# Running up and down projections of an MLP alternately by token block

## The chip, the cores and the metric

One Trainium2 chip, all 8 cores, each with its own eighth of the batch (one prompt sequence of 2048 tokens and 64 sample tokens) and all the weights. The metric is the device time of the slowest core in microseconds.

## What is computed

One inference step of a two-layer decoder. Layer 0 mixes tokens by gated linear attention, layer 1 by a state-space recurrence (S5); each is followed by the same kind of MLP, and each sub-layer is wrapped in two RMS norms. Only the MLP is touched. Its part of the reference, for layer i:

```python
h = _rmsnorm(x, prm['g_pre_mlp'][i])
f = jnp.square(jax.nn.relu(h @ prm['w_up'][i])) @ prm['w_down'][i]
x = x + _rmsnorm(f, prm['g_post_mlp'][i])
```

x has 2112 rows of 1024 on each core; `w_up` is 1024 x 4096, `w_down` 4096 x 1024.

## The kernel before, in words

The program is written through a small scheduler class `Prog` (lines 38 to 144). `op` and `dma` append an instruction to the queue of one engine, and `_deps` (line 56) puts semaphore waits ahead of it, from the names in `reads` and `writes`: an instruction waits for the last writer of what it reads, and for the last writer and all readers of what it writes. Each engine then runs its queue strictly in the order in which the Python code emitted it. As every instruction is made in one helper, all have line 35 in the profile, so rows are told apart by their tiles.

`mlp_phase` (line 1045) runs twice, once for each layer. The tokens are cut in two ways: into 5 `blocks` (four of 512 tokens and one of 64, line 1064) and into 17 `tiles` (sixteen of 128 rows and one of 64, line 1063). The hidden dimension of 4096 is cut into 8 passes of 512 (`NBF`). A pass `b` has two parts:

- Up (lines 1091 to 1104): for every block, four groups `fc` of 8 matmuls fill one of two PSUM buffers `psu`; ACT takes the relu into one of two `ar`; DVE squares it into `aT[b % 2]`. In pass 0 the pre-norm of the next block is emitted ahead of each block (`pre_block`, line 1074): loads of `xt` on SP, squares and roots on ACT, scaling on DVE, transposes on PE, a copy to `hT` on ACT.
- Down (lines 1107 to 1122): for every tile, 8 matmuls with N = 512 fill one of two PSUM buffers `psd`; in pass 0 ACT copies it to the accumulator `facc`, later DVE adds it. In the last pass each tile is finished at once: `load` of `xt`, `postnorm_res` (ACT, DVE, and an addition on POOL into `xo`) and `store`.

`aT{b % 2}` is one name for all blocks, so the first down matmul waits for the last square of the pass.

The weights are loaded by POOL's DMA queue, with a cast from float32 to bfloat16. `wu` has two buffers, `wd` one. `load_wu` (line 1066) issues 8 DMAs and `load_wd` (line 1070) 4, and all DMAs of one call write the same name, so that each waits for the one before it. `load_wu(b + 2)` (line 1106) is emitted after the up part of pass b, and waits for its matmuls; `load_wd(b + 1)` (line 1124) is emitted after the down part, and waits for its matmuls. In POOL's queue the order of a pass is therefore: eight loads of wu, four of wd.

Of the kernel before, what the change touches and what calls it, by code (L numbers as in the profile page):

```python
# [13 lines left out]
AF = mybir.ActivationFunctionType  # L14
ALU = mybir.AluOpType
# [18 lines left out]
def I(method, *a, **k):  # L34
    return lambda e: getattr(e, method)(*a, **k)  # L35
# [622 lines left out]
def build(stage=99):  # L658
# [11 lines left out]
    with contextlib.ExitStack() as ges:  # L670
        P = Prog(nc, ges)
# [5 lines left out]
        def store(dst, src, sname, sem):  # L677
            P.dma("sp", I("dma_start", out=dst, in_=src), sem, reads=(sname if isinstance(sname, list) else [sname]))

        @contextlib.contextmanager  # L680
        def phase():
            with contextlib.ExitStack() as st:
                def sb(n, s, d):
                    uid[0] += 1
                    return st.enter_context(nc.sbuf_tensor(f"{n}_u{uid[0]}", s, d))

                def ps(n, s, d):
                    uid[0] += 1
                    return st.enter_context(nc.psum_tensor(f"{n}_u{uid[0]}", s, d))
                yield sb, ps  # L690
                P.barrier()
                if os.environ.get("K_MULTIBLOCK", "0") == "1":
                    P.flush()

        def mk_norm_env(sb, tag, nhn=2, ntmp=1):
            env = {"r": 0}
            env["junk"] = sb("junk" + tag, [128, D], F32)
            env["stat"] = sb("stat" + tag, [128, 4, 4], F32)
            env["eps"] = sb("eps" + tag, [128, 1], F32)
            env["hn"] = [sb(f"hn{tag}{i}", [128, D], BF16) for i in range(nhn)]  # L700
            env["tmps"] = [sb(f"ntmp{tag}{i}", [128, D], F32) for i in range(ntmp)]
            env["tk"] = 0
            env["ident"] = sb("ident" + tag, [128, 128], BF16)
            P.op("dve", I("memset", env["eps"][:], EPS), writes=["eps"])
            load(env["ident"][:], "ident", T["ident_bf"])
            return env
# [38 lines left out]
        def load_gain(sb, name, src_row):  # L745
            t = sb(name, [128, D], F32)
            load(t[:], name, src_row.partition_broadcast(128))
            return t
# [296 lines left out]
        def mlp_phase(layer, src_p, src_s, dst_p, dst_s):  # L1045
            NT = SEQ + NS
            NBF = FF // 512
            with phase() as (sb, ps):
                env = mk_norm_env(sb, "m", nhn=2, ntmp=2)
                gpre = load_gain(sb, "gpre", T["g_pre_mlp"][layer:layer + 1, :])  # L1050
                gpost = load_gain(sb, "gpost", T["g_post_mlp"][layer:layer + 1, :])
                hT = sb("hT", [128, 8, NT], BF16)
                facc = sb("facc", [128, 17, D], F32)
                aT = [sb(f"aT{i}", [128, 4, NT], BF16) for i in range(2)]
                wu = [sb(f"wu{i}", [128, 8, 512], BF16) for i in range(2)]
                wd = sb("wd", [128, 4, D], BF16)
                xt = [sb(f"xt{i}", [128, D], F32) for i in range(2)]
                xo = [sb(f"xo{i}", [128, D], F32) for i in range(2)]
                ar = [sb(f"ar{i}", [128, 512], BF16) for i in range(2)]
                psd = [ps(f"psd{i}", [128, D], F32) for i in range(2)]  # L1060
                psT = ps("psT", [128, 8, 128], BF16)
                psu = [ps(f"psu{i}", [128, 512], F32) for i in range(2)]
                tiles = [(src_p, dst_p, r, 128, r) for r in range(0, SEQ, 128)] + [(src_s, dst_s, 0, NS, SEQ)]
                blocks = [(t0, 512) for t0 in range(0, SEQ, 512)] + [(SEQ, NS)]

                def load_wu(b):
                    for kc in range(8):
                        load(wu[b % 2][:, kc, :], f"wu{b % 2}", T["w_up"][layer][kc * 128:(kc + 1) * 128, b * 512:(b + 1) * 512], eng="pool", sem=f"wu{b % 2}")

                def load_wd(b):  # L1070
                    for fc in range(4):
                        load(wd[:, fc, :], "wd", T["w_down"][layer][b * 512 + fc * 128:b * 512 + (fc + 1) * 128, :], eng="pool", sem="wd")

                def pre_block(bi_):
                    t0, n = blocks[bi_]
                    its = [tt for tt in tiles if t0 <= tt[4] < t0 + n]
                    for p0 in range(0, len(its), 2):
                        ks = []
                        for i_, (src, dst, r, m, col) in enumerate(its[p0:p0 + 2]):
                            load(xt[i_][0:m, :], f"xt{i_}", src[r:r + m, :], sem=f"xt{i_}")  # L1080
                            ks.append(prenorm_a(env, xt[i_][0:m, :], f"xt{i_}", m, gpre, "gpre"))
                        for i_, (src, dst, r, m, col) in enumerate(its[p0:p0 + 2]):
                            prenorm_b(env, ks[i_], psT, "psT/x", m, hT[:, :, col:col + m], f"hT{bi_}")

                load_wu(0)
                load_wd(0)
                load_wu(1)
                ku = 0
                for b in range(NBF):
                    a_b = aT[b % 2]  # L1090
                    for bi_, (t0, n) in enumerate(blocks):
                        if b == 0:
                            if bi_ == 0:
                                pre_block(0)
                            if bi_ + 1 < len(blocks):
                                pre_block(bi_ + 1)
                        for fc in range(4):
                            pu = psu[ku % 2]
                            a_ = ar[ku % 2]
                            P.op("pe", [I("matmul", pu[:, 0:n], lhsT=wu[b % 2][:, kc, fc * 128:(fc + 1) * 128], rhs=hT[:, kc, t0:t0 + n], start=(kc == 0), stop=(kc == 7)) for kc in range(8)],  # L1100
                                 reads=[f"wu{b % 2}", f"hT{bi_}"], writes=[f"psu{ku % 2}/x"])
                            P.op("act", I("activation", out=a_[:, 0:n], in_=pu[:, 0:n], func=AF.Relu), reads=[f"psu{ku % 2}/x"], writes=[f"ar{ku % 2}"])
                            P.op("dve", I("tensor_tensor", out=a_b[:, fc, t0:t0 + n], in0=a_[:, 0:n], in1=a_[:, 0:n], op=ALU.mult), reads=[f"ar{ku % 2}"], writes=[f"aT{b % 2}"])
                            ku += 1
                    if b + 2 < NBF:
                        load_wu(b + 2)
                    for i_, (src, dst, r, m, col) in enumerate(tiles):
                        pd = psd[i_ % 2]
                        fns = []
                        for half in range(2):  # L1110
                            for fc in range(4):
                                fns.append(I("matmul", pd[0:m, half * 512:(half + 1) * 512], lhsT=a_b[:, fc, col:col + m], rhs=wd[:, fc, half * 512:(half + 1) * 512], start=(fc == 0), stop=(fc == 3)))
                        P.op("pe", fns, reads=[f"aT{b % 2}", "wd"], writes=[f"psd{i_ % 2}/x"])
                        if b == 0:
                            P.op("act", I("copy", out=facc[0:m, i_, :], in_=pd[0:m, :]), reads=[f"psd{i_ % 2}/x"], writes=[f"f{i_}"])
                        else:
                            P.op("dve", I("tensor_tensor", out=facc[0:m, i_, :], in0=pd[0:m, :], in1=facc[0:m, i_, :], op=ALU.add), reads=[f"psd{i_ % 2}/x", f"f{i_}"], writes=[f"f{i_}"])
                        if b == NBF - 1:
                            xi = i_ % 2
                            load(xt[xi][0:m, :], f"xt{xi}", src[r:r + m, :], sem=f"xt{xi}")  # L1120
                            postnorm_res(env, facc[0:m, i_, :], f"f{i_}", m, gpost, "gpost", xt[xi][0:m, :], f"xt{xi}", xo[i_ % 2][0:m, :], f"xo{i_ % 2}", eng2="pool")
                            store(dst[r:r + m, :], xo[i_ % 2][0:m, :], f"xo{i_ % 2}", f"xo{i_ % 2}")
                    if b + 1 < NBF:
                        load_wd(b + 1)

# [16 lines left out]
        if stage == 2:  # L1142
            mlp_phase(0, T["xa_p"], T["xa_s"], T["yp"], T["ys"])
            return nc
# [52 lines left out]
```

How the kernel before makes its waits and increments, by code:

```python
                def body(eng):  # L130
                    for it in q[engname]:
                        if it[0] == "wait":
                            eng.wait_ge(sems[it[1]], it[2])
                        else:
                            ins = it[1](eng)
                            if it[2] is not None:
                                ins.then_inc(sems[it[2]], it[3])
```

## Time and profile before

| | us |
|---|---|
| two timed runs, slowest core | 4204.56 and 4248.73, median 4226.64 |
| the profiled execution | 4205.3 |
| its span on the slowest core | 4203.7 |
| spans of the eight cores | 4184.0 to 4203.7 |
| PE busy (share of the span) | 2411.7 (57%) |
| DVE busy | 1628.5 (39%) |
| ACT busy | 1188.0 (28%) |
| POOL busy | 622.0 (15%) |

Rows of the trace are in microseconds from the start of the span of the slowest core. PE is the matrix engine, PEld its weight loads; a row of the timeline merges like instructions that follow one another. "[1.05 <-DVE aT_u L35]" says how long the engine had been idle before, and whose end released it. The granted clock is the share of TensorE's full 2.4 GHz that it was given.

### The profile page before, as it was taken

How to read it: one execution, taken by the hardware profiler on the slowest of the kernel's cores; microseconds unless marked ns; L12 is line 12 of the kernel's file. 1: busy time of each engine (PE TensorE's matmuls, PEld its weight loads, DVE VectorE, ACT ScalarE, POOL GpSimd, SP SyncE). 2: the span in 40 equal slices, each digit the busy share in tenths (PEclk: the TensorE clock that was granted, in tenths of full speed). 3: DMA queues.
4: the chain of work that ended last, by engine and by line, in shares of the span. 5: the costliest groups of instructions: out<-in, count | busy, mean ns of one | idle time of the engine just before them, and what ended most of it. 6: DMA issues, size and time to landing. Idle time of an engine off the chain costs nothing.

```text
span 4203.7 us, 42696 instructions; the slowest of 8 cores (4184.0 to 4203.7 us)
## 1 busy us (share of the span) xinstructions
PE 2411.7 (57%) x11868; PEld 1099.3 (26%) x11868; DVE 1628.5 (39%) x2968; ACT 1188.0 (28%) x2191; POOL 622.0 (15%) x767
## 2 busy tenths in 40 slices
PE   1554554554554227999830346566555292799972
PEld 0222222222222113444310222222222141344430
DVE  0322332323332321444437622665667132144442
ACT  1343443443342024211210132222322163411121
POOL 0110110110010000111035100232223121010112
PEclk9676776676675558999965566555555596899995
DMA  6001001001001243222130031000000234322213
GB/s 113 9 25 30 10 21 31 10 21 30 10 21 49 85 129 70 36 36 36 36 137 15 6 96 53 1 1 1 1 1 1 51 125 121 66 32 34 38 43 128
DMA packets 96706, 184.77 MB, mean 44 GB/s; under 512 B 21296, under 2 KB 56128, under 8 KB 96192
## 3 DMA queue, kind: packets, MB, share of 16 engines
q1 hardware_dynamic: 63040, 133.76, 10.0%
q0 software_dynamic: 33440, 48.30, 8.1%
q8 instruction: 106, 1.74, 0.2%
q14 instruction: 120, 0.98, 0.1%
HBM read 186.23 MB, written 44.07 MB: 55 GB/s over the span
## 4 chain that ended last, share of the span: by engine, by line
PE 45%; DMA 14%; DVE 12%; ACT 12%; issue 11%; POOL 5%; SPq 1%; DVEq 1%; ACTq 0%; POOLq 0%
PE psu_u L35 17%; PE psd_u L35 10%; PE b_u L35 8%; DMA xt_u<-xa_p 6%; POOL xo_u L35 3%; PE bq_u L35 2%; ACT zT_u L35 2%; ACT L35 2%; PE bE_u L35 2%; DMA win_u<-gla_w_in 1%; PE psU_u L35 1%; DVE ogb_u L35 1%; ACT junkg_u L35 1%; PE psY_u L35 1%; DVE ssum_u L35 1%
## 5 line engine op out<-in xcount | busy, mean ns | idle before, releaser
L35 PE MATMUL psd_u<-wd_u,aT_u 128*128 128x512 bf16 (+1 forms) x2176 | 521.9, 401 | 111.6 <-DVE facc_u L35 93.8
L35 PE MATMUL psu_u<-hT_u,wu_u 128*128 128x512 bf16 (+1 forms) x2560 | 479.5, 348 | 20.2 <-ACT ar_u L35 20.2
L35 ACT ACTIVATE ar_u<-psu_u 128x512 bf16<-128x512 f32 (+1 forms) x320 | 165.5, 522 | 702.4 <-PE psu_u L35 688.4
L35 DVE TENSOR_TENSOR facc_u<-psd_u,facc_u 128x1024 f32<-128x1024 f32 (+1 forms) x238 | 291.2, 1223 | 135.6 <-PE psd_u L35 135.6
L35 PEld LDWEIGHTS psd_u<-wd_u,aT_u 128*128 128x128 bf16 (+1 forms) x2176 | 207.3, 102 | 419.6 <-issue 234.9
L35 PE MATMUL b_u<-win_u,hT_u 128*64 128x512 bf16 x1056 | 264.1, 409 | 61.8 <-ACT sr_u L35 58.8
L35 DVE TENSOR_TENSOR aT_u<-ar_u 128x512 bf16<-128x512 bf16 (+1 forms) x320 | 121.3, 379 | 455.9 <-ACT ar_u L35 452.9
L35 PEld LDWEIGHTS psu_u<-hT_u,wu_u 128*128 128x128 bf16 x2560 | 222.2, 99 | 279.1 <-issue 46.0
L35 ACT ACT_TABLE_LOAD x134 | 171.9, 1283 | 282.4 <-PE pgb_u L35 86.2
L35 PE MATMUL psu_u<-ufm_u,sel_u 128*128 128x256 bf16 x512 | 238.3, 627 | 9.0 <-DMA sel_u<-sel 9.0
L35 PE MATMUL b_u<-v_u,att_u 64*64 64x256 bf16 x132 | 48.7, 369 | 314.2 <-DVE att_u L35 255.1
L35 PEld LDWEIGHTS b_u<-win_u,hT_u 128*64 128x64 bf16 x1056 | 120.0, 118 | 203.4 <-issue 116.7
L35 POOL DMA_DIRECT2D wu_u<-w_up x128 | 67.6, 528 | 620.7 <-DMA wu_u<-w_up 363.2
L35 PE MATMUL psY_u<-U_u,W_u 128*128 128x256 bf16 x64 | 23.7, 370 | 231.3 <-ACT HfinP_u L35 203.7
L35 POOL TENSOR_TENSOR xo_u<-ntmpg_u,xr_u 128x1024 f32<-128x1024 f32 (+1 forms) x17 | 39.7, 2337 | 784.4 <-DVE ntmpg_u L35 784.4
L35 POOL TENSOR_TENSOR sr_u<-sr_u,ghead_u 64x512 bf16<-64x512 bf16 x66 | 76.0, 1152 | 519.6 <-ACT sr_u L35 512.6
L35 PE MATMUL bq_u<-identg_u,hng_u 64*128 64x64 bf16 x264 | 19.2, 234 | 189.2 <-DVE statg_u L35 130.0
L35 DVE SCALAR_TENSOR_TENSOR S_u<-S_u,decay_u,bE_u 128x256 f32<-128x256 f32 x128 | 61.5, 481 | 167.9 <-PE bE_u L35 156.6
L35 ACT CAST Sbf_u<-S_u 128x256 bf16<-128x256 f32 x128 | 51.7, 404 | 252.7 <-DVE att_u L35 205.2
L35 POOL COPY HA_u<-HB_u 128x4 f32<-128x4 f32 (+3 forms) x128 | 82.3, 662 | 273.3 <-DVE HB_u L35 270.5
L35 PE MATMUL b_u<-wout_u,oT_u 128*128 128x512 bf16 (+1 forms) x272 | 98.4, 541 | 28.9 <-ACT oT_u L35 28.9
L35 PE MATMUL psT_u<-identm_u,hnm_u 128*128 128x128 bf16 (+1 forms) x272 | 32.5, 295 | 142.3 <-DVE statm_u L35 96.5
(249 smaller groups left out, 3857.7 us busy)
## 6 DMA issues: line engine op xcount, KB each, us to landing
xt_u<-xa_p SPq DMA_DIRECT2D x96, 512.0 KB, 4.3
xa_p<-xo_u SPq DMA_DIRECT2D x48, 512.0 KB, 2.9
wu_u<-w_up POOLq DMA_DIRECT2D x128, 128.0 KB, 2.9
wd_u<-w_down POOLq DMA_DIRECT2D x64, 256.0 KB, 4.0
xt_u<-xp SPq DMA_DIRECT2D x32, 256.0 KB, 5.0
xr_u<-xp SPq DMA_DIRECT2D x16, 512.0 KB, 5.1
S_u<-sg SPq DMA_DIRECT2D x4, 2048.0 KB, 13.3
glas<-Sn_u SPq DMA_DIRECT2D x4, 2048.0 KB, 8.7
```

Of the source, the lines that this page charges most:

```text
L35: return lambda e: getattr(e, method)(*a, **k)
```

## The change

Up and down projection are made functions of one token block, `up_tb` and `down_tb`, and a pass runs them in turns: up 0, up 1, down 0, up 2, down 1, up 3, down 2, up 4, down 3, (load_wu), down 4, (load_wd). The squares get one name for each block, `aT{b % 2}_{bi_}`. In pass 0 the pre-norms of blocks 0 and 1 come first, and that of block `bi_ + 2` ahead of up block `bi_ + 1`, as before. `load_wu(b + 2)` is emitted ahead of down block 4, with the last up block's matmuls as what it waits for; `load_wd(b + 1)` after down block 4. The matmuls, buffers and loads themselves are the same. The diff, with the bodies of both functions cut to what changes in them:

```diff
-                for b in range(NBF):
+                def up_tb(b, bi_):
+                    t0, n = blocks[bi_]
                     a_b = aT[b % 2]
-                    for bi_, (t0, n) in enumerate(blocks):
-                        if b == 0:
-                            if bi_ == 0:
-                                pre_block(0)
-                            if bi_ + 1 < len(blocks):
-                                pre_block(bi_ + 1)
-                        for fc in range(4):
+                    for fc in range(4):
...
-                            P.op("dve", I("tensor_tensor", out=a_b[:, fc, t0:t0 + n], in0=a_[:, 0:n], in1=a_[:, 0:n], op=ALU.mult), reads=[f"ar{ku % 2}"], writes=[f"aT{b % 2}"])
+                        P.op("dve", I("tensor_tensor", out=a_b[:, fc, t0:t0 + n], in0=a_[:, 0:n], in1=a_[:, 0:n], op=ALU.mult), reads=[f"ar{k_}"], writes=[f"aT{b % 2}_{bi_}"])
...
-                    if b + 2 < NBF:
-                        load_wu(b + 2)
+                def down_tb(b, bi_):
+                    t0, n = blocks[bi_]
+                    a_b = aT[b % 2]
                     for i_, (src, dst, r, m, col) in enumerate(tiles):
+                        if not (t0 <= col < t0 + n):
+                            continue
                         pd = psd[i_ % 2]
...
-                        P.op("pe", fns, reads=[f"aT{b % 2}", "wd"], writes=[f"psd{i_ % 2}/x"])
+                        P.op("pe", fns, reads=[f"aT{b % 2}_{bi_}", "wd"], writes=[f"psd{i_ % 2}/x"])
...
+                nb_ = len(blocks)
+                for b in range(NBF):
+                    if b == 0:
+                        pre_block(0)
+                        pre_block(1)
+                    up_tb(b, 0)
+                    for bi_ in range(nb_):
+                        if b == 0 and bi_ + 2 < nb_:
+                            pre_block(bi_ + 2)
+                        if bi_ + 1 < nb_:
+                            up_tb(b, bi_ + 1)
+                        if bi_ == nb_ - 1 and b + 2 < NBF:
+                            load_wu(b + 2)
+                        down_tb(b, bi_)
                     if b + 1 < NBF:
                         load_wd(b + 1)
```

## Rows read from the trace of the kernel before

**Rows 1.** The page's 40 slices: busy tenths of PE, and granted TensorE clock in tenths
```profile
PE   1554554554554227999830346566555292799972
...
PEclk9676776676675558999965566555555596899995
```

**Rows 2.** Windows of layer 0's MLP: busy us of each engine, granted clock, DMA share, GB/s
```profile
1576.60:1650.30 73.70, 45.17 (x235) 21.79 (x232) 20.23 (x37) 32.03 (x56) 5.27 (x10) 0.73 0.36 84
...
1681.00:2049.70 368.70, 354.86 (x1778) 156.35 (x1778) 169.14 (x221) 63.05 (x121) 33.76 (x64) 1.00 0.23 32
...
2081.00:2204.00 123.00, 50.39 (x136) 15.95 (x136) 45.81 (x51) 24.54 (x51) 38.83 (x17) 0.66 0.38 135
```

**Rows 3.** Timeline of PE: start us, us, what, count, idle before and its releaser
```profile
1649.89 0.39 PE L35 MATMUL psu_u<-hT_u,wu_u 128*128 128x64 bf16 x8 [0.45 <-ACT ar_u L35]
...
1680.98 28.03 PE L35 MATMUL psu_u<-hT_u,wu_u 128*128 128x512 bf16 x136
...
1710.90 0.39 PE L35 MATMUL psu_u<-hT_u,wu_u 128*128 128x64 bf16 x8 [0.30 <-ACT ar_u L35]
...
1712.35 29.80 PE L35 MATMUL psd_u<-wd_u,aT_u 128*128 128x512 bf16 x136 [1.05 <-DVE aT_u L35]
...
2081.05 5.36 PE L35 MATMUL psd_u<-wd_u,aT_u 128*128 128x512 bf16 x24 [1.05 <-DVE aT_u L35]
...
3630.20 0.39 PE L35 MATMUL psu_u<-hT_u,wu_u 128*128 128x64 bf16 x8 [0.45 <-ACT ar_u L35]
...
4063.97 5.36 PE L35 MATMUL psd_u<-wd_u,aT_u 128*128 128x512 bf16 x24 [1.13 <-DVE aT_u L35]
```

**Rows 4.** Timeline of POOL, same columns: DMA issues of the weights
```profile
1573.66 0.53 POOL L35 DMA_DIRECT2D wd_u<-w_down  x1 [6.28 <-DMA wd_u<-w_down]
...
1711.84 0.53 POOL L35 DMA_DIRECT2D wu_u<-w_up  x1 [16.21 <-PE psu_u L35]
...
1736.10 0.53 POOL L35 DMA_DIRECT2D wu_u<-w_up  x1 [2.96 <-DMA wu_u<-w_up]
...
1742.68 0.53 POOL L35 DMA_DIRECT2D wd_u<-w_down  x1 [6.05 <-PE psd_u L35]
...
3554.34 0.53 POOL L35 DMA_DIRECT2D wu_u<-w_up  x1 [5.99 <-DMA wu_u<-w_up]
...
3554.86 0.54 POOL L35 DMA_DIRECT2D wd_u<-w_down  x1
...
3559.96 0.53 POOL L35 DMA_DIRECT2D wd_u<-w_down  x1 [4.56 <-DMA wd_u<-w_down]
```

**Rows 5.** Waits of layer 0, 1681 to 2049: us in total, times, longest
```profile
POOL wu_u L35 <- DMA wu_u<-w_up: 102.8, 35, 3.6
...
POOL wd_u L35 <- DMA wd_u<-w_down: 72.0, 18, 4.5
```

**Rows 6.** The page's DMA issues: KB each, median us from issue to landing
```profile
wu_u<-w_up POOLq DMA_DIRECT2D x128, 128.0 KB, 2.9
...
wd_u<-w_down POOLq DMA_DIRECT2D x64, 256.0 KB, 4.0
```

**Rows 7.** Timeline of PE and ACT in pass 0, columns as in rows 3
```profile
1576.63 9.56 PE L35 MATMUL psu_u<-hT_u,wu_u 128*128 128x512 bf16 x32
...
3583.07 8.16 PE L35 MATMUL psu_u<-hT_u,wu_u 128*128 128x512 bf16 x32
...
1610.84 0.60 ACT L35 ACTIVATE ar_u<-psu_u 128x512 bf16<-128x512 f32 x1 [0.85 <-PE psu_u L35]
...
1611.33 1.05 ACT L35 ACTIVATE junkm_u<-xt_u 128x1024 f32<-128x1024 f32 x1
```

**Rows 8.** Chain that ended last, layer 0's last pass: start us, us, what
```profile
2120.82 0.32 SPq L35
...
2121.24 4.00 DMA xt_u<-xa_p
...
2125.50 2.34 POOL xo_u L35
```

More of the change, by code:

```diff
@@ L1087, in mlp_phase @@
                 load_wu(1)
-                ku = 0
-                for b in range(NBF):
+                ku = [0]
+                def up_tb(b, bi_):
+                    t0, n = blocks[bi_]
                     a_b = aT[b % 2]
-                    for bi_, (t0, n) in enumerate(blocks):
-                        if b == 0:
-                            if bi_ == 0:
-                                pre_block(0)
-                            if bi_ + 1 < len(blocks):
-                                pre_block(bi_ + 1)
-                        for fc in range(4):
[L1098 to L1102, printed above, removed]
-                            P.op("dve", I("tensor_tensor", out=a_b[:, fc, t0:t0 + n], in0=a_[:, 0:n], in1=a_[:, 0:n], op=ALU.mult), reads=[f"ar{ku % 2}"], writes=[f"aT{b % 2}"])
-                            ku += 1
-                    if b + 2 < NBF:
-                        load_wu(b + 2)
@@ new lines, in up_tb @@
+                    for fc in range(4):
+                        k_ = ku[0] % 2
+                        pu, a_ = psu[k_], ar[k_]
+                        P.op("pe", [I("matmul", pu[:, 0:n], lhsT=wu[b % 2][:, kc, fc * 128:(fc + 1) * 128], rhs=hT[:, kc, t0:t0 + n], start=(kc == 0), stop=(kc == 7)) for kc in range(8)],
+                             reads=[f"wu{b % 2}", f"hT{bi_}"], writes=[f"psu{k_}/x"])
+                        P.op("act", I("activation", out=a_[:, 0:n], in_=pu[:, 0:n], func=AF.Relu), reads=[f"psu{k_}/x"], writes=[f"ar{k_}"])
+                        P.op("dve", I("tensor_tensor", out=a_b[:, fc, t0:t0 + n], in0=a_[:, 0:n], in1=a_[:, 0:n], op=ALU.mult), reads=[f"ar{k_}"], writes=[f"aT{b % 2}_{bi_}"])
+                        ku[0] += 1
```

## The prediction

> **What bounds the kernel now.** I read the 40 slices first. PE is nearly full in two stretches only, the two MLP layers, and there the granted clock is at its top [rows 1]. The change lies in these two, so the rest of the span (gated linear attention, S5) is left alone. Next come the windows of one MLP layer. Passes 1 to 6 over the hidden blocks (1681 to 2049.7) have PE busy 354.9 of 368.7 us at a granted clock of 1.00, that is 2.4 GHz. Pass 0 (1576.6 to 1650.3) has 45.2 of 73.7 at 0.73, the last (2081 to 2204) 50.4 of 123 at 0.66 [rows 2]. So PE bounds the middle, and other things bound the ends.
>
> The timeline of PE prices one middle pass. The down projections of passes 1 and 7 start at 1712.35 and 2081.05, so a pass takes 368.7/6 = 61.45 us. A down projection of 17 tiles takes 29.80: 1.75 a tile, 7.0 for a token block of four tiles. The up projection's 136 matmuls take 28.03, of which about 0.4 is the first group of the small block: 27.6 for 16 groups, 6.9 a token block. The small block's four groups end at 1711.29, 2.7 after the wide ones, and 1.05 more passes before the down projection starts [rows 3].
>
> The last pass is bounded elsewhere: the chain goes store issue, load of xt, POOL addition, store issue. From the store at 2120.82 to the end of the next addition at 2127.84 are 7.0 us a tile [rows 8], against 1.75 on PE.
>
> The POOL timeline gives the fourth chain, which costs nothing now. POOL issues the weight loads, and each load of one buffer waits for the one before, because the helper marks the whole buffer as written. For wu there are 35 such waits of 102.8 us, 2.94 each, and with the issue of 0.53 that is 3.47 a load; for wd 18 of 72.0, so 4.0 + 0.53 = 4.53 a load [rows 4, 5]. The eight wu loads of a pass start 0.55 after the end of the up projection (1711.84) and the eighth is issued at 1736.10. wd has one buffer, so its four loads wait for the down projection: the first goes out at 1742.68, 0.53 after PE's end at 1742.15. They need 4 x 4.53 = 18.1 us, under an up projection of 28.
>
> **The change, part by part.** *The inner wait.* The down projection of a block now runs one up block after its squares were written. The 1.05 us before each down projection goes, and the small block's groups find both psu buffers free: I take 1.6 for it (four groups of 0.39) in place of 2.7, bounds 1.6 and 2.7. A pass of pure PE work is then 4 x 6.9 + 4 x 7.0 + 1.75 + 1.6 = 59.0, a gain of 2.5 if nothing else is late. ACT and DVE are no limit: 63 and 169 us busy of 368.7 [rows 2], and their work per pass is the same.
>
> *The cover of the weight loads.* This is the large term. load_wu(b+2) still starts when PE has finished the last up block, but only down block 3 and the one sample tile follow in that pass: 7.0 + 1.75 = 8.75 us, where 30 followed before. load_wd(b+1) still stands behind the eight wu loads in POOL's queue, and down block 0 of the next pass, which needs all of wd, comes after only two up blocks. Count from the end of the last up block, U:
> - PE arrives at down block 0 of the next pass at U + 8.75 + 13.8 = U + 22.6.
> - POOL issues the first wu load at U + 0.55, the eighth 7 x 3.47 = 24.3 later. The first wd load follows directly: after an eighth wu load at 3554.34 it was issued at 3554.86, 0.52 later. wd is free by then (U + 9.3). Such a first wd load took 0.53 + 4.56 = 5.1 until the next could go, and 6.81 in the other layer, both beside activation loads [rows 4]; 4.53 is the lower end, 6.81 the upper, and I take 5.1. Three more make 13.6. In all 0.55 + 24.3 + 0.52 + 5.1 + 13.6 = 44.0.
> - PE waits 44.0 - 22.6 = 21.4 us.
>
> *The restart.* After such a wait PE begins at the lower clock. No row has an idle of 21 us between two runs of these matmuls; the nearest are the up blocks of pass 0, each after a stretch in which PE made only transposes. Six blocks of 32 matmuls start so; they take 8.16 to 9.56 (mean 8.71) in place of 6.9 [rows 7]. I take 1.8 us a restart, bounds 1.2 and 2.7.
>
> *The loop.* From wd's arrival to the next U, PE has down 0, up 2, down 1, up 3, down 2, up 4: 3 x 7.0 + 2 x 6.9 + 1.6 + 1.8 = 38.2. A pass becomes 44.0 + 38.2 = 82.2 in place of 61.45, six times a layer.
>
> *Before pass 7* no wu load is left (b = 6). wd is asked for 0.53 after the down projection and lands 18.1 later, at U + 8.75 + 18.6 = U + 27.4; PE waits 4.8.
>
> *Pass 0.* Three down blocks now run before U. They could hide in the gaps in which PE waits for normalisation. I give them no cover: ACT takes the square of the next block directly after the last relu of an up block (1610.84, then 1611.33 [rows 7]), and ACT's copies of the inserted down block now stand between. So each adds 7.0 and the difference of a copy to a relu, some 0.4; with 1.1 saved in the small block U(0) comes 3 x 7.4 - 1.1 = 21.1 later. The lower bound is -1.1, were all hidden. wd of pass 0 is there: its second load goes out at 1573.66, two more follow, and the first down block starts past 1610.
>
> *The last pass.* Up blocks 2 to 4 of pass 7 (15.4 us) now lie inside the 7.0 us chain of 17 tiles. POOL has two tiles of slack there (two ntmp buffers), 14 us, against 6.9 of an up block, or 13.8 at half clock; so they cost nothing, and 15.4 a layer if that cover fails. The first tile starts cold: 1.7. The chain itself stays, as SP's queue has the same order.
>
> *Sum.* From U(0) to down block 0 of pass 7: 6 x 82.2 + 27.4 = 520.6. Before: 1650.28 to 2081.05 = 430.8, and 3630.59 to 4063.97 = 433.4 in the other layer [rows 3]. So 89.8 and 87.2 more; with 21.1 + 1.7 each, 112.6 + 110.0 = 222.6. The profiled execution took 4205.3 us (span 4203.7): 4205.3 + 222.6 = 4428 us, or +5.3%. It stands at the lower of the two timed runs (4204.56 and 4248.73, median 4226.64), and my number is for runs like it.
>
> *A rule on the loads.* Here the landing medians are 2.9 us for a wu load (128 KB) and 4.0 for a wd load (256 KB) [rows 6]: twice the bytes, 1.4 times the time. The Trainium skill (DMA: Bandwidth & Descriptors, Anatomy of one DMA — SWDGE (gpsimd) path) has a fixed 2.0 us per transfer, most of it the wait for completion, plus bytes over 436 GB/s. That speaks against a change that shortens the cover of twelve loads of which each waits for the one before. By its figures the loads would land in 2.3 and 2.6 us, the chain would be an estimated 33 us in place of 44.0, and the kernel would end near 4290, still slower. The trace has durations for the same transfers, so they stand.
>
> **The rivals.**
> *A: the loads keep their cover*, and the change brings what it is arranged for. A pass is 59.0, U(0) to down 7 is 6 x 59.0 + 22.6 = 376.6, that is 54 to 57 us less; with +21.1 in pass 0 some 34 less a layer, 4137 us (-1.6%); with pass 0's down blocks hidden too, 4093. This is faster than before. It decides where the twelve loads take under 22.6 us, 1.9 a load. For it: DMA engines are busy only 23% of passes 1 to 6 [rows 2]. Against it: the loads wait for one another, not for bandwidth, and the mean interval is 3.47 us for wu and 4.53 for wd [rows 4, 5].
> *B: only wd's own refill counts*, because the wu loads ahead of it get out of its way. The wait is 4.8 in each pass, a pass 27.4 + 38.2 = 65.6, and the sum 6 x 65.6 + 27.4 = 421.0: 10 to 12 less, 21.1 and 1.7 more, 4228 us (+0.5%). Against it: one queue, in order, and the first row after an eighth wu load is the wd load.
> *C: the clock stays down for longer* than the rows show, say for all of the 7.0 us of down block 0 at half rate: 7.0 in place of 1.8 at 14 restarts, 4501 us. For it: the waits are longer than any in the rows.
>
> **How the numbers follow.** The forecast 0.88, C 0.05, B 0.04, A 0.03. The forecast's terms move it by -7 to +20 (first wd load), -8 to +13 (restart), up to +15 (small block) and +31 (last pass), and down by up to 44 (pass 0 hidden). Together 4375 to 4480, which leaves out A, B and C. A measurement of this kernel can tell about 2% from no change. Slower by that has the forecast and C, 0.93; within it fall B and most of A, 0.05; faster is A with pass 0 hidden, 0.02.
>
> **What would show it.** Right: wd's first issue follows the eighth wu issue by half a microsecond, and POOL no longer waits for PE there; PE waits about 21 us on wd before down block 0 in passes 1 to 6 and about 5 before pass 7, so twelve long waits and two short ones; passes of 82 us; the granted clock of the middle stretch falls below 1.00; the last pass keeps its 7 us a tile. Wrong: down block 0 with no wait on a DMA, passes near 59 or 66, or a b = 0 stretch that hardly grows.

## The result, and the profile after

| | before | after |
|---|---|---|
| median of all runs, us | 4207.96 (10 runs) | 4450.24 (11 runs) |
| ratio, with its 95% interval | | 1.0549 (1.0512 to 1.0587) |
| the profiled execution / its span | 4205.3 / 4203.7 | 4444.69 / 4443.2 |
| spans of the eight cores | 4184.0 to 4203.7 | 4423.0 to 4443.2 |

The kernel became 5.5% slower. In some executions of any of these kernels one die runs at a lower clock and the time is some per cent longer; the ratios here leave those out, the medians do not.

In the 40 slices of the page of after, the two MLP stretches, where PE stood at 9 with the clock at 9 [rows 1], now show PE at 6 to 8 and the clock mostly at 8:

```profile
PE   1555465455533267677730466656652747867773
...
PEclk8676677567655578888865575555555867788886
```

The windows show where the time went. Columns: stretch, length, busy us and count of PE, PEld, DVE, ACT and POOL, granted clock, DMA share, GB/s. First comes layer 0: pass 0 up to the end of its last up block U(0), then U(0) to the first down block of pass 7, then the last pass; the other two are short stretches of layer 1.

```profile
1574.70:1666.80 92.10, 63.21 (x333) 30.70 (x331) 19.92 (x36) 43.90 (x68) 5.39 (x11) 0.82 0.30 69
1666.80:2187.20 520.40, 385.86 (x1881) 169.79 (x1880) 173.44 (x232) 72.91 (x135) 40.09 (x76) 0.88 0.19 27
2187.20:2316.50 129.30, 58.69 (x232) 23.28 (x232) 53.30 (x63) 29.51 (x63) 40.73 (x17) 0.71 0.37 130
3822.70:3856.00 33.30, 33.30 (x128) 13.81 (x127) 13.20 (x16) 4.78 (x8) 0.00 (x0) 0.81 0.00 0
3913.00:3941.00 28.00, 28.00 (x132) 12.31 (x130) 13.19 (x16) 4.78 (x8) 0.00 (x0) 1.00 0.00 1
```

The second row has 385.9 us of PE work in 520.4 us. So 134.5 us of that stretch PE stood idle, where before it stood idle for 14 of 369 [rows 2]. What it waited for stands in the waits of the same stretch (us in total, times, longest):

```profile
PE psd_u L35 <- DMA wd_u<-w_down: 127.8, 6, 22.2
...
POOL wd_u L35 <- PE psd_u L35: 51.4, 1, 51.4
```

Six waits on the load of wd make 127.8 of the 134.5 us; the wait ahead of pass 7, at the very end of the stretch, makes 4.0 more. POOL waited for PE ahead of a wd load only once in the stretch, where that wait came in every pass before ([rows 4], 6.05 us). The timeline of PE puts each wait in its place; the columns are those of [rows 3]:

```profile
1606.43 7.07 PE L35 MATMUL psd_u<-wd_u,aT_u 128*128 128x512 bf16 x32
...
1710.57 8.61 PE L35 MATMUL psd_u<-wd_u,aT_u 128*128 128x512 bf16 x32 [21.15 <-DMA wd_u<-w_down]
1719.01 7.07 PE L35 MATMUL psu_u<-hT_u,wu_u 128*128 128x512 bf16 x32
...
1792.24 8.69 PE L35 MATMUL psd_u<-wd_u,aT_u 128*128 128x512 bf16 x32 [21.17 <-DMA wd_u<-w_down]
...
2121.89 9.36 PE L35 MATMUL psd_u<-wd_u,aT_u 128*128 128x512 bf16 x32 [20.29 <-DMA wd_u<-w_down]
...
2187.18 7.03 PE L35 MATMUL psd_u<-wd_u,aT_u 128*128 128x512 bf16 x24 [4.04 <-DMA wd_u<-w_down]
...
3813.25 9.65 PE L35 MATMUL psd_u<-wd_u,aT_u 128*128 128x512 bf16 x32 [16.94 <-DMA wd_u<-w_down]
3822.73 8.58 PE L35 MATMUL psu_u<-hT_u,wu_u 128*128 128x512 bf16 x32
...
3904.25 9.06 PE L35 MATMUL psd_u<-wd_u,aT_u 128*128 128x512 bf16 x32 [18.58 <-DMA wd_u<-w_down]
3913.15 7.07 PE L35 MATMUL psu_u<-hT_u,wu_u 128*128 128x512 bf16 x32
```

Three things are to be seen. Down block 0 waits 20 to 22 us in passes 1 to 6 and 4.0 before pass 7 (the rows of 3813 and 3904 are layer 1, where the wait is also shorter; the part on the prediction comes back to them). After each long wait its 32 matmuls take 8.6 to 10.0 us, where the next 32 take 7.07: the granted clock was 0.59 in the wait from 1689.4 to 1710.5, 0.83 in the block behind it (1710.6 to 1719.0), and 1.00 from there to 1746.6. And the passes start 81.67 us apart at first, (2121.89 − 1710.57)/5 = 82.26 in the mean, in place of 61.45.

Who makes PE wait is seen in the timeline of POOL in pass 0, beside [rows 4]:

```profile
1667.29 0.53 POOL L35 DMA_DIRECT2D wu_u<-w_up  x1 [53.64 <-PE psu_u L35]
...
1691.57 0.53 POOL L35 DMA_DIRECT2D wu_u<-w_up  x1 [2.94 <-DMA wu_u<-w_up]
1692.13 0.53 POOL L35 DMA_DIRECT2D wd_u<-w_down  x1
1697.24 0.53 POOL L35 DMA_DIRECT2D wd_u<-w_down  x1 [4.59 <-DMA wd_u<-w_down]
...
1706.45 0.53 POOL L35 DMA_DIRECT2D wd_u<-w_down  x1 [4.03 <-DMA wd_u<-w_down]
```

The eight wu loads go out from 1667.29 to 1691.57, 3.47 us apart. wd had been free since about 1675, yet its first load is issued at 1692.13, right behind them, and its fourth at 1706.45. That one lands at 1710.5, and PE starts at 1710.57. The loads themselves are what they were [rows 6]:

```profile
wu_u<-w_up POOLq DMA_DIRECT2D x128, 128.0 KB, 3.0
wd_u<-w_down POOLq DMA_DIRECT2D x64, 256.0 KB, 4.0
```

The last pass keeps its 7.1 us a tile (store issue to the end of the next addition) by the same chain as before [rows 8]:

```profile
2264.20 0.32 SPq L35
...
2264.61 4.09 DMA xt_u<-xa_p
...
2268.96 2.34 POOL xo_u L35
```

By parts, with the stretches of the prediction:

| us more than before | predicted | layer 0 | layer 1 |
|---|---|---|---|
| pass 0: first up block to U(0) | 21.1 | 92.0 − 73.6 = 18.4 | 100.8 − 71.5 = 29.3 |
| U(0) to down block 0 of pass 7 | 89.8 / 87.2 | 520.4 − 430.8 = 89.6 | 532.3 − 433.4 = 98.9 |
| the last pass | 1.7 | 1.4 | 2.4 |
| sum | 112.6 / 110.0 | 109.4 | 130.6 |

The two sums make 240.0; the spans differ by 239.5.

### The profile page after: what moved, and what is told of

It reads as the page before. It is cut to its first block, busy times and chain, and to the rows that moved or that the text cites. A ratio compares the mean times of both kernels' runs of the same rounds, so it can differ in the third digit from the quotient of the medians.

```text
span 4443.2 us, 42408 instructions; the slowest of 8 cores (4423.0 to 4443.2 us)
## 1 busy us (share of the span) xinstructions
PE 2448.1 (55%) x11868; PEld 1117.2 (25%) x11868; DVE 1631.8 (37%) x2968; ACT 1188.2 (27%) x2191; POOL 622.5 (14%) x767
## 4 chain that ended last, share of the span: by engine, by line
PE 39%; DMA 22%; issue 12%; DVE 11%; ACT 11%; POOL 4%; SPq 1%; DVEq 0%; ACTq 0%; POOLq 0%
PE psu_u L35 11%; PE psd_u L35 8%; PE b_u L35 8%; DMA wu_u<-w_up 6%; DMA wd_u<-w_down 5%; DMA xt_u<-xa_p 3%; POOL xo_u L35 2%; PE bq_u L35 2%; ACT L35 2%; ACT zT_u L35 2%; PE bE_u L35 1%; PE psU_u L35 1%; DMA win_u<-gla_w_in 1%; PE pgb_u L35 1%; DVE ogb_u L35 1%
## 5 line engine op out<-in xcount | busy, mean ns | idle before, releaser
L35 PE MATMUL psd_u<-wd_u,aT_u 128*128 128x512 bf16 (+1 forms) x2176 | 540.3, 409 | 290.5 <-DMA wd_u<-w_down 258.5
L35 PE MATMUL psu_u<-hT_u,wu_u 128*128 128x512 bf16 (+1 forms) x2560 | 503.9, 358 | 51.9 <-ACT ar_u L35 51.9
L35 PEld LDWEIGHTS psd_u<-wd_u,aT_u 128*128 128x128 bf16 (+1 forms) x2176 | 217.1, 104 | 598.1 <-issue 425.3
L35 POOL TENSOR_TENSOR sr_u<-sr_u,ghead_u 64x512 bf16<-64x512 bf16 x66 | 76.1, 1152 | 520.4 <-ACT sr_u L35 513.4
L35 PE MATMUL bq_u<-hT_u,win_u 128*128 128x256 bf16 (+2 forms) x648 | 87.9, 303 | 44.3 <-DMA win_u<-gla_w_in 36.5
```

## The experiments

The theory: the twelve loads of a pass go one after another through POOL's queue, and their 44 us no longer fit under the 22.6 us of work that PE still has before it needs wd. One rival explanation is that running up and down blocks in turns is slow in itself (clock, PSUM buffers, ACT in the way). Another is that the loads are slow for want of bandwidth, so that they would be late in any order. Each kernel below was compared with the kernel before.

### 1 and 2. Fewer loads ahead of wd

The changed kernel with wd's loads first, and with wd between the two halves of wu's:

```diff
-                        if bi_ == nb_ - 1 and b + 2 < NBF:
-                            load_wu(b + 2)
...
                     if b + 1 < NBF:
                         load_wd(b + 1)
+                    if b + 2 < NBF:
+                        load_wu(b + 2)
```

```diff
-                            load_wu(b + 2)
+                            load_wu(b + 2, 0, 4)
...
                     if b + 1 < NBF:
                         load_wd(b + 1)
+                    if b + 2 < NBF:
+                        load_wu(b + 2, 4, 8)
```

> load_wd(b+1) is issued ahead of load_wu(b+2). Theory (POOL's load chain sets the pace, and of it the eight wu loads ahead of wd): wd is asked for 0.5 us after down block 4 and lands 18.1 later, as it does now ahead of pass 7 only; PE waits 4 to 5 us in each of passes 1 to 7 in place of 21, so 12 x 17 = about 200 us less than the changed kernel, 4235 to 4245 us, near the kernel before. Rival (the finer turns of up and down on PE are what costs, whatever the queue does): no change from the changed kernel, 4430 to 4450.

> Four wu loads, then the four of wd, then the other four of wu. Theory: the first wd load goes out at U + 0.55 + 3 x 3.47 + 0.52 = U + 11.5, the last lands at U + 30.2, PE is there at U + 22.6: waits of 7.6 us in place of 21.4, 12 x 13.8 = 166 us less than the changed kernel, about 4275 us, between e1_wd_first and the changed kernel and in proportion to the loads ahead of wd. Rival (only whether wd is first counts, or the queue does not count): equal to one of the two, 4240 or 4440.

Measured: 4238.51 us, ratio 1.0072 (1.0048 to 1.0096), and 4278.35 us, ratio 1.0157 (1.0123 to 1.0190). Both came out as the theory had it. One down block 0 of each, from the timeline of PE, first of wd first, then of wd after four:

```profile
1760.79 8.77 PE L35 MATMUL psd_u<-wd_u,aT_u 128*128 128x512 bf16 x32 [4.81 <-DMA wd_u<-w_down]
```

```profile
1777.63 9.28 PE L35 MATMUL psd_u<-wd_u,aT_u 128*128 128x512 bf16 x32 [7.86 <-DMA wd_u<-w_down]
```

With 0, 4 and 8 wu loads ahead the mean pass of layer 0 is 65.7, 69.3 and 82.3 us and the wait 3.4 to 5.3, 7.1 to 9.2 and 20.3 to 22.2 us. From 4 to 8 the pass grows by 13.0; four loads at 3.47 are 13.9. From 0 to 4 it grows by 3.6 only, because wd isn't free until 9.3 us after U, and the first of the wu loads run in that time anyway. So the price is that of the queue ahead of wd, load by load, and it is the theory's. The first of the two kernels is what rival B described (a pass of 65.6 us there). The matmuls are the same in number and order in all three, so running them in turns isn't what costs 20 us.

### 3. A second buffer for wd

wd is loaded a whole pass ahead. To make room the squares keep one buffer:

```diff
-                aT = [sb(f"aT{i}", [128, 4, NT], BF16) for i in range(2)]
+                aT = [sb("aT0", [128, 4, NT], BF16)] * 2
...
-                wd = sb("wd", [128, 4, D], BF16)
+                wd = [sb(f"wd{i}", [128, 4, D], BF16) for i in range(2)]
...
-                    if b + 1 < NBF:
-                        load_wd(b + 1)
+                    if b + 2 < NBF:
+                        load_wd(b + 2)
```

> wd gets a second buffer and is loaded a pass ahead; aT keeps one buffer to make room (its old readers are done four blocks earlier). Theory: the twelve loads of a pass take 46 us one after another and have the whole pass of 59 us; no wait on wd, a granted clock of 1.00 in passes 1 to 7, a pass of 59 us; 4125 to 4150 us, 1.5% under the kernel before. Rival (turns on PE cost): passes above 61.45, not faster than 4205.

Measured: 4145.16 us, ratio 0.9860 (0.9816 to 0.9904). No wait on wd is left. Timeline of PE, the first down blocks of passes 1 and 6, and then the window of the middle passes of layer 0:

```profile
1691.97 7.17 PE L35 MATMUL psd_u<-wd_u,aT_u 128*128 128x512 bf16 x32
...
1986.78 7.25 PE L35 MATMUL psd_u<-wd_u,aT_u 128*128 128x512 bf16 x32
```

```profile
1691.90:2044.00 352.10, 347.46 (x1736) 156.73 (x1768) 169.33 (x221) 62.10 (x119) 34.84 (x66) 1.00 0.25 34
```

PE is busy for 347.5 of 352.1 us at a granted clock of 1.00, and a pass takes (1986.78 − 1691.97)/5 = 59.0 us in the mean. This is rival A made real: a pass of 59.0 and 4137 us were its prices, and this kernel's profiled execution took 4140.7. So the interleave does what it is arranged for, 2.5 us a pass less than 61.45, once wd is there.

### 4. The same order and buffers, loads that don't wait for one another

The changed kernel, but each load writes a name of its own and has a semaphore of its own; the readers wait for all of them:

```diff
-                        load(wu[b % 2][:, kc, :], f"wu{b % 2}", ...
+                        load(wu[b % 2][:, kc, :], f"wu{b % 2}_{kc}", ...
...
-                        load(wd[:, fc, :], "wd", ...
+                        load(wd[:, fc, :], f"wd_{fc}", ...
```

> Each load has a name and semaphore of its own, so that no load waits for another; one wd buffer and the order stay. Theory (the loads are late because each waits for the one before): wu's eight are out at U + 4.8, wd's four follow PE's end of down block 4 at U + 9.3; as the loads keep the DMA engines busy 14 us of a pass now, all have landed near U + 20, PE is there at U + 22.6: no wait or a short one, 4125 to 4180 us. Rival (transfers are bound by bandwidth or by POOL, not by waiting for one another): the wait stays above 10 us, over 4300 us.

Measured: 4164.23 us, ratio 0.9891 (0.9867 to 0.9915). POOL issues the eight and the four each in one go:

```profile
1678.87 4.23 POOL L35 DMA_DIRECT2D wu_u<-w_up  x8 [133.72 <-PE psu_u L35]
1687.62 2.12 POOL L35 DMA_DIRECT2D wd_u<-w_down  x4 [4.52 <-PE psd_u L35]
```

```profile
1700.83 7.09 PE L35 MATMUL psd_u<-wd_u,aT_u 128*128 128x512 bf16 x32
...
1995.51 7.09 PE L35 MATMUL psd_u<-wd_u,aT_u 128*128 128x512 bf16 x32
```

The first rows are POOL's timeline, the second PE's, in passes 1 and 6: down block 0 has no wait, and a pass takes (1995.51 − 1700.83)/5 = 58.9 us in the mean. wd still has one buffer and still stands behind eight wu loads. So the price isn't one of bandwidth: the order and the single buffer cost time only together with a third thing, that each load waits for the one before. A single load took longer to land (5.9 us for wd, 6.4 for wu in the median, against 4.0 and 3.0), but they overlap. This kernel is some 20 us slower than that with two buffers, with passes of the same length; experiment 6 shows where these may come from.

### 5. PE kept busy through the wait

The changed kernel with matmuls that nobody reads, into a spare PSUM bank, ahead of down block 0: 92 in passes 1 to 6, 16 in pass 7.

```diff
+                        if bi_ == 0 and b > 0:
+                            P.op("pe", [I("matmul", psx[:, :], lhsT=wu[b % 2][:, 0, 0:128], rhs=hT[:, 0, 0:512], start=True, stop=True) for _ in range(92 if b < NBF - 1 else 16)],
+                                 reads=[f"wu{b % 2}", "hT0"], writes=["psx/x"])
```

> The changed kernel with 92 matmuls (16 in pass 7) ahead of down block 0, which write a PSUM bank that nobody reads: 92 x 0.216 = 19.9 us, inside the wait of 20 to 22. They leave the wait's end where it is and change only what PE did before it. Theory (down block 0 takes 8.6 to 10.0 us in place of 6.92 because the granted clock fell during the wait): it takes 6.9 to 7.1 in passes 1 to 7, 12 x 2.2 = 26 us less than the changed kernel, 4405 to 4425 us. Rival (the block is slow because wd has only just landed, or by the order of its matmuls): it stays at 8.6 or more and the time at 4430 to 4450.

Measured: 4433.93 us, ratio 1.0497 (1.0420 to 1.0574), a median above the band expected. The interval overlaps that of the changed kernel, so the time alone doesn't settle it. The rows do, for the price of one restart:

```profile
1718.12 7.09 PE L35 MATMUL psd_u<-wd_u,aT_u 128*128 128x512 bf16 x32 [1.68 <-DMA wd_u<-w_down]
...
1776.94 20.02 PE L35 MATMUL psx_u<-hT_u,wu_u 128*128 128x512 bf16 x92
1796.79 7.09 PE L35 MATMUL psd_u<-wd_u,aT_u 128*128 128x512 bf16 x32
```

Behind 20 us of matmuls in place of 20 us of nothing, the 32 matmuls of down block 0 take 7.09 us; in the changed kernel they take 8.6 to 10.0. The granted clock is 1.00 in the spare matmuls and in the block behind them. The work is the same, and PE's activity ahead of it is what differs. That wd had only just landed isn't the reason: in the first row it had, and the block took 7.09 us too. A pass of layer 0 was 78.7 us here in the mean, 3.6 less than in the changed kernel: more than the restart of 2.0, since the loads also came somewhat quicker (21 waits of POOL for a wd load made 82.9 us, and 89.1 there). Why they did is open.

### 6. The kernel before, with loads that don't wait

The edit of experiment 4 in the kernel before, to see whether the loads had been hidden there.

> The kernel before with loads that don't wait for one another, as in e4_loads_at_once. Theory (there the load chain lay under 30 us of work on either side): nothing gained in passes 1 to 7, passes stay at 61.4 us; at the start of a layer twelve loads at once compete with the loads of xt, up to 9 us later a layer, so 4200 to 4225 us. Rival (loads at once are worth time in themselves, which is why e4_loads_at_once fell under the kernel before): 4140 to 4180 us.

Measured: 4227.62 us, ratio 1.0051 (1.0031 to 1.0071): no gain, a little over the band expected. No pass became shorter: most stay at 61.5 us, two in layer 0 took 62.8 and 63.2. So before the change the chain of loads cost nothing. Part of the small loss sits at the start of a layer, where the timeline of ACT shows its first square waiting for xt; first this kernel, then the kernel before:

```profile
1551.69 1.06 ACT L35 ACTIVATE junkm_u<-xt_u 128x1024 f32<-128x1024 f32 x1 [22.10 <-DMA xt_u<-xa_p]
```

```profile
1543.25 1.06 ACT L35 ACTIVATE junkm_u<-xt_u 128x1024 f32<-128x1024 f32 x1 [17.21 <-DMA xt_u<-xa_p]
```

All weight loads now go out at once, beside the loads of xt. Of the 8.4 us between the two rows 3.5 stood before the loads began: SP issues the first xt at 1538.33 here and at 1534.78 in the kernel before. From its issue to the square are 13.4 us here and 8.5 there, so the burst delays it by 4.9 us. The later loads of xt are late as well, and from the first weight load to the first up block of layer 0 are 52.1 us in place of 42.7. In experiment 4 that up block starts at 1586.7, 12 us later than in the changed kernel, which speaks for the same cause.

### 7. The kernel before, with one name for each block of squares

Only the names change, not the order:

```diff
-                            P.op("dve", ..., reads=[f"ar{ku % 2}"], writes=[f"aT{b % 2}"])
+                            P.op("dve", ..., reads=[f"ar{ku % 2}"], writes=[f"aT{b % 2}_{bi_}"])
...
-                        P.op("pe", fns, reads=[f"aT{b % 2}", "wd"], writes=[f"psd{i_ % 2}/x"])
+                        P.op("pe", fns, reads=[f"aT{b % 2}_{min(col // 512, 4)}", "wd"], writes=[f"psd{i_ % 2}/x"])
```

> The kernel before, order unchanged, with one name for the squares of each block, so that the first down matmul no longer waits for the last square of the pass. Theory: of the 2.5 us that a pass without load waits gains, the wait of 1.05 us is this one: 16 x 1.05 = 17 us less, about 4190 us, a ratio of 0.996. Rival (PE meets the next wait at once, that on a PSUM buffer or on the small block's relu): within 3 us of before.

Measured: 4186.61 us, ratio 0.9946 (0.9899 to 0.9993). Timeline of PE:

```profile
1707.53 0.39 PE L35 MATMUL psu_u<-hT_u,wu_u 128*128 128x64 bf16 x8 [0.45 <-ACT ar_u L35]
1707.76 29.84 PE L35 MATMUL psd_u<-wd_u,aT_u 128*128 128x512 bf16 x136
...
1767.70 29.84 PE L35 MATMUL psd_u<-wd_u,aT_u 128*128 128x512 bf16 x136
```

The down projection follows the small block with no wait, where it waited 1.05 us [rows 3]. These two rows lie 59.94 us apart, and the mean of the six passes of layer 0 is 60.0. So 1.4 of the 2.5 us that the interleave can bring come from the name alone, with no load moved.

### 8. The last pass

From [rows 8] a store stands ahead of the next load of xt in SP's queue, and this chain sets the 7 us a tile. The kernel of experiment 3 and, by itself, the kernel before were given the load of the next tile's xt ahead of the store:

```diff
-                            load(xt[xi][0:m, :], f"xt{xi}", src[r:r + m, :], sem=f"xt{xi}")
+                            if i_ == 0:
+                                load_x(0)
                             postnorm_res(...)
+                            if i_ + 1 < len(tiles):
+                                load_x(i_ + 1)
                             store(...)
```

> e3_two_wd, and in the last pass the load of xt for the next tile stands ahead of the store of this one in SP's queue. Theory (the last pass is bound by store, load, addition one after another, 7.0 us a tile, and turns on PE gave nothing there): the chain breaks and DVE (1.2 + 1.3 us) with ACT between sets about 4.5 us a tile: 17 x 2.5 x 2 = 85 us less than e3_two_wd, 4045 to 4075 us, 3 to 4% under the kernel before. Rival (the POOL addition or the store sets the 7.0 us): 4130 to 4145 us.

> The same kernel as e8_two_wd_xt_ahead, whose interval was too wide for a verdict. Theory: 4060 to 4085 us, ratio 0.965 to 0.972. Rival (its first run was a lucky one): above 4110 us.

> The kernel before with only the load of xt moved ahead of the store in SP's queue. Theory (the last pass's chain of store, load and addition is a matter of its own, not touched by the change): 17 tiles at 4.5 us in place of 7.0, 43 us a layer, about 4120 us, ratio 0.98; the gain of e8_two_wd_xt_ahead over e3_two_wd is then the same size. Rival (the shorter chain only helps where up blocks lie between the tiles): within 20 us of before.

Measured, with the second buffer: 4110.81 us, ratio 0.9772 (0.9649 to 0.9895), and repeated 4090.49 us, ratio 0.9722 (0.9656 to 0.9789), both with medians above the bands expected; the kernel before with this edit alone: 4126.01 us, ratio 0.9780 (0.9747 to 0.9814), as expected. POOL's additions in the last pass of layer 0, first of the former, then of the latter:

```profile
2079.39 2.35 POOL L35 TENSOR_TENSOR xo_u<-ntmpm_u,xt_u 128x1024 f32<-128x1024 f32 x1 [2.14 <-DVE ntmpm_u L35]
...
2088.36 2.35 POOL L35 TENSOR_TENSOR xo_u<-ntmpm_u,xt_u 128x1024 f32<-128x1024 f32 x1 [2.13 <-DVE aT_u L35]
2099.02 2.35 POOL L35 TENSOR_TENSOR xo_u<-ntmpm_u,xt_u 128x1024 f32<-128x1024 f32 x1 [8.32 <-DVE ntmpm_u L35]
```

```profile
2110.24 2.35 POOL L35 TENSOR_TENSOR xo_u<-ntmpm_u,xt_u 128x1024 f32<-128x1024 f32 x1 [2.13 <-DVE ntmpm_u L35]
2114.73 2.35 POOL L35 TENSOR_TENSOR xo_u<-ntmpm_u,xt_u 128x1024 f32<-128x1024 f32 x1 [2.14 <-DVE ntmpm_u L35]
```

A tile takes 4.49 us in place of 7.0. In the interleaved order an up block lies between two groups of four tiles, and the step there is 10.7 us. This is one reason why the gain over experiment 3 stays under the 85 us expected: by the profiled executions (4140.73, then 4073.13 and 4082.62) it is 68 and 58 us, and the steps longer than 4.49 make 15 us in layer 0 of the first run. This version beats both kernels, by 2.8% in the repeated run, but most of that belongs to the last pass and not to the change: the kernel before gets 2.2% from it alone, and the two intervals overlap.

### 9. The last pass in the old order

The kernel of experiment 8 with pass 7 as before: all up blocks, then all down blocks.

> e8_two_wd_xt_ahead with pass 7 in the old order, all up blocks and then all down blocks. In e8's trace each up block among the last tiles opens a gap of 6 us in the POOL additions, as its relus and squares stand behind those of the tiles on ACT and DVE: pass 7 there takes 110 us, in the old order 28 + 2 + 17 x 4.5 = 106. Theory: 4 us a layer less, 8 us in all. Rival (the turns still hide the up blocks): up to 15 us a layer more.

Measured: 4127.69 us (4080.46 to 4211.29), too scattered for a ratio; inconclusive by time, though its lowest two, 4080.46 and 4085.46, lie among those of experiment 8 (from 4073.13). In the traces pass 7 of layer 0 takes 111.2 us from its first up block to the end of the last addition, and 110.0 and 110.4 in the two runs of experiment 8. The steps of 10.7 us are gone, but the additions start later by as much:

```profile
2071.73 2.35 POOL L35 TENSOR_TENSOR xo_u<-ntmpm_u,xt_u 128x1024 f32<-128x1024 f32 x1 [63.46 <-DVE ntmpm_u L35]
2076.14 2.35 POOL L35 TENSOR_TENSOR xo_u<-ntmpm_u,xt_u 128x1024 f32<-128x1024 f32 x1 [2.06 <-DVE ntmpm_u L35]
2080.91 2.35 POOL L35 TENSOR_TENSOR xo_u<-ntmpm_u,xt_u 128x1024 f32<-128x1024 f32 x1 [2.42 <-DMA xt_u<-xa_p]
```

No gain shows, where 4 us a layer had been expected.

## Why the prediction was right

The direction, the mechanism and most sizes held: 4428 us forecast, with 4375 to 4480 around it, and 4450.24 measured. By its steps:

- **The chain of loads** (44.0 us after U): measured 43.8 for pass 1 of layer 0 (the fourth wd load has landed when PE starts at 1710.57; U was 1666.75), and 43.0 to 44.9, in the mean 44.0, over passes 1 to 6. Experiments 1 to 4 show that this is the cause, and [rows 4, 5] had its two intervals. The first wd load took 5.1 us there, the value chosen from the one row that had it, and 4.6 to 6.1, in the mean 5.3, over the six passes.
- **The wait before down block 0** (21.4): 20.3 to 22.2 in layer 0. Before pass 7 (4.8): 4.0 and 4.2.
- **The pass** (82.2): 82.26 in layer 0. U(0) to down block 0 of pass 7 (520.6): 520.4.
- **The restart** (1.8): after the wait the six blocks of layer 0 take 9.10 us in the mean where the others take 7.09, so 2.0 more. The mean lies within the bounds of 1.2 and 2.7; the longest block (10.01) was 2.9 over. The prediction's 1.8 is a little lucky: it set how long a row lasts (8.71) against the distance from block to block (6.9), which is 0.2 shorter than a row; like against like the blocks of pass 0 [rows 7] gave 1.6. The loop came out right all the same (38.3 us for 38.2), since the 7.0 taken for a down block was 6.92. Experiment 5 shows that PE's idleness is what sets this price.
- **The small block** (1.6 for 2.7): 1.5 in layer 0.
- **Pass 0** (21.1, with no cover for three down blocks): 18.4 in layer 0, between the slowest cores of the two traces; core against core it is 18.5 to 22.7. ACT, with the last relu of block 1 done, makes four copies of the down block first and only then the next square, as assumed: that square starts 7.7 us after the start of the relu (1606.80, then 1614.50), where 0.5 lay between them before [rows 7]. The 2.7 us that the 18.4 lacks stand elsewhere: the first three up blocks of pass 0 took 24.8 us together and 27.5 in the trace before (9.56, 9.02 and 8.95). In the first of them the granted clock was 0.86 against 0.74 before; what made that difference was not tried.
- **The last pass** (1.7, 7 us a tile kept): 1.4, and 7.1 a tile [rows 8]. The cover of the up blocks by the two buffers held there.
- **What the sum left out**: layer 1 cost 130.6 us in place of 110.0. The prediction knew two prices for a block, at full clock and behind a wait, and none for a clock that stays between. From about 3703 to 3904 in layer 1 the granted clock on this core was 0.81 in most of PE's work: the window 3822.7 to 3856 shows it, and 32 matmuls take 8.58 us there, 7.07 in the last row. Three down blocks of pass 0 and one pass of 91.0 us (3813.25 to 3904.25) lie in it. The loop's 38.2 us of PE work are stretched, the chain of loads hangs behind it, and the wait shrinks only to 18.6. Against layer 0 pass 0 cost 10.9 us more and the stretch from U(0) to down block 0 of pass 7 cost 9.3 more; that one pass is 8.7 longer than the 82.26 of layer 0. The other cores of the same trace tell what the rest of the sum is worth. On cores 2 to 5, where in passes 1 to 6 of layer 1 only the block behind the wait took longer than 7.3 us, layer 1 from its first up block to down block 0 of pass 7 grew by 107.0, 107.9, 110.6 and 114.8 us, each against the same core before; the prediction had 21.1 + 87.2 = 108.3. On cores 0, 1, 6 and 7, which show blocks of 8.58 us, it grew by 127 to 131. In layer 0 the eight cores grew by 105.1 to 115.6, in the mean 110.5, for 21.1 + 89.8 = 110.9. So up to pass 7 the sum holds within 7 us on every core where that clock is absent. What put the clock there was not tried.

The sentence on the Trainium skill's rule (DMA: Bandwidth & Descriptors, Anatomy of one DMA — SWDGE (gpsimd) path) came out on the side of the trace: by its figures the landings would be an estimated 2.3 and 2.6 us and the kernel near 4290, and the loads kept 3.0 and 4.0. Its other point, that most of a load's fixed time is the wait for completion, agrees with experiment 4, where twelve loads that don't wait for one another fit under the 22 us that twelve in a row overran by 21; no trace here parts that wait from the transfer.

Of the rivals, A and B became experiments 3 and 1 and met their prices (passes of 59.0 and 65.7 against 59.0 and 65.6); neither was the changed kernel. C, with the clock down for all of down block 0, would have shown 32 matmuls of 14 us; the longest was 10.0.

## What to carry to other kernels

A transfer that costs nothing has a budget: the work that lies between its earliest issue and its first use. When a change brings the use nearer, count the whole queue ahead of that transfer, each wait between its loads included, against what is left of the budget; here it was 44 us against 22.6, where the kernel before had a whole pass of 61. And split a dependency's name before reordering for it: here the name alone brought 1.4 of the 2.5 us a pass that the reordering could.

## What the hardware showed beyond that

The granted clock also stood between the two levels of 1.2 and 2.4 GHz. In the changed kernel it was 0.81 in most of PE's work from about 3703 to 3904 on core 7, and core 6 has the same 8.58 us for 32 matmuls there (at 3818.59); on cores 0 and 1 it came at about 4055 and stayed to the end of the passes. On cores 2 to 5 no block of passes 1 to 6 of layer 1 but that behind the wait took more than 7.3 us. On core 7 it began in pass 0, among the gaps there, and ended at the restart behind the wait of 18.58 us. From the timeline of PE of the changed kernel, first core 1, then core 2 at the same time:

```profile
4063.36 8.58 PE L35 MATMUL psd_u<-wd_u,aT_u 128*128 128x512 bf16 x32
```

```profile
4072.18 7.07 PE L35 MATMUL psu_u<-hT_u,wu_u 128*128 128x512 bf16 x32
```

More work for PE doesn't bring it by itself: with two buffers for wd (experiment 3) all eight cores ran at 1.00 through the same stretch of layer 1, PE almost never idle. The window of its core 7:

```profile
3700.00:3900.00 200.00, 198.65 (x996) 88.72 (x994) 96.79 (x124) 34.57 (x66) 21.64 (x41) 1.00 0.28 39
```

The Trainium skill (TensorE: Matmul & The Clock Gate, Part 1: The HAM clock gate) has a limiter that takes a whole die to 13/16 of the clock once three of its cores run dense matmuls. The level agrees with 0.81; the condition doesn't agree with these rows, since the densest kernels ran at 1.00 and since two cores of a die slowed while the other two did not.

Weight loads issued all at once delayed the first load of xt by 4.9 us at the start of layer 0 (experiment 6: 13.4 us from issue to use in place of 8.5), though POOL issues the ones and SP the others.

The restart is paid after short waits as well: 1.7 us (8.77 in place of 7.09) after the 4.81 us of experiment 1, where 2.0 in the mean are paid after 21. In experiment 1 the granted clock was still 1.00 in that wait, and 0.81 in the block behind it.
